# Delta-net decay matrix: TensorE products replaced by gate rows read back by DMA

## The chip, the cores and the metric

The kernel runs on one core of a Trainium2 chip. Time is device microseconds of one execution; the kernel before took 1506.51 us (median of 3 runs, 1506.06 to 1506.79). TensorE (PE) multiplies, VectorE (DVE), ScalarE (ACT) and GpSimd (POOL) work elementwise, SyncE (SP) issues DMAs; ACT and GpSimd issue DMAs too, each in line with its other instructions. Engines run their own instruction lists in order and wait for each other through semaphores.

## The reference, cut to what matters

One layer of a streaming encoder on 2,112 prompt rows with padding and 32 sample rows: projections, three groups of heads (window attention, stick-breaking attention, gated delta net), a gate and an output projection. The change touches the delta net alone. For chunks of 64 rows and four heads it needs a decay matrix from the running sum of the gates `g`:

```python
gc = jnp.cumsum(g, axis=-1)
incl = jnp.tril(jnp.ones((blk, blk), dtype=bool))
decay = jnp.exp(jnp.where(incl, gc[..., :, None] - gc[..., None, :], NEG))
a_mat = jnp.where(strict, jnp.einsum('nbhid,nbhjd->nbhij', kb, k) * decay, 0.0)
qk = jnp.einsum('nbhid,nbhjd->nbhij', q, k) * decay
```

In the kernel a tile holds two chunks, one on each half of the 128 partitions. The partition is the key row j, the free index the query row i. So an element is exp(gc[i] - gc[j]) for j <= i, else 0. `ngc`, which is -gc with the key row on the partition, goes in as the bias of the exponential; gc[i] has to be spread over the partitions, with -1e30 where j > i.

## The kernel before, in words

The stages run one after the other: `rows_and_conv` (normalisation, first projections, convolution, gates), `delta_net`, window attention, stick-breaking attention, output. Two of them matter here.

**`rows_and_conv`** ends with 36 convolution units `q` (`UNITS`) and a tail of six. Each engine's list is written out by unit. At unit 31 TensorE forms the cumulated gates of all 17 tiles in `gsum` (L753), DVE copies them negated to `cx["ngc"]` one unit later (L621).

**`delta_net`** takes 17 tiles of 128 rows (m = 0 to 16). While tile m is inverted, level by level, the state recursion of tile m-1 runs. Between these small products TensorE does the *side projection*: 17 column tiles of the large input projection times 6 row blocks, 102 units of eight pieces, three matmuls a piece (L817). `POINTS` says how many pieces stand at each of 12 places of a tile: 8 after the kq products, 5 and 4 before the first turn of X, and so on, 42 in all. Two PSUM banks take the units in turn. ACT copies a finished unit to `side_stage` (L836), SP stores it, and `products` waits for the copy of the unit two before (L814). GpSimd loads the next row block when a block's last unit is done (L848).

Around the change a tile goes so:

- GpSimd, `triangle_gates(m)` (L970): a triangle of ones times the gates `g`, to `tg`. It stands after the six level masks of tile m-1 (L1001).
- TensorE, `decay(m)`: a bf16 identity times the -1e30 mask (L1032), then a block of ones in fp32 times `tg` (L1033). It sums to gc[i] in the PSUM bank `b_dr`. The output transposes of the tile before stand ahead of it (L1135), the key products `kq` (L1049) follow.
- ACT: four exponentials, one a head, from that bank with `ngc` as bias (L1218).
- TensorE, `rows(m)`: after 24 side matmuls, four transposes of keys and values (L1038) into the same bank, hence after the exponentials.
- ACT: the value rows are copied (L1222). Then `load_tile(m+1)` issues the next tile's loads, qk_ring (L1201) and v_ring (L1202). In tile 0 three loads of `vprev` follow (L1206, L1207). Only then come the staging copies of the units that ended meanwhile (`keep_beside`, L836).
- DVE: products with the decay (L1263, L1267), then the scaled key rows and the residual. GpSimd masks the levels (L1001), and TensorE turns X (L1063).

Of the kernel before, what the change touches and what calls it, by code (L numbers as in the profile page):

```python
# [16 lines left out]
F32 = mybir.dt.float32  # L17
# [6 lines left out]
P = 128  # L24
# [38 lines left out]
M_ID, M_DT, M_A0, M_A1, M_B = 0, 128, 192, 320, 576  # L63
# [3 lines left out]
def shape_constants():  # L67

    r = np.arange(P)
    same = r[:, None] // CH == r[None, :] // CH  # L70
    cf = np.zeros((P, NCF), np.float32)
    cf[:, C_ID:C_ID + P] = np.eye(P)
    cf[:, C_TRI:C_TRI + P] = same & (r[:, None] <= r[None, :])
    cf[:, C_BLK:C_BLK + P] = same
    cf[:, C_LO:C_LO + P] = (r < CH)[:, None]
    cf[:, C_HI:C_HI + P] = (r >= CH)[:, None]
    j, i = r[:, None] % CH, np.arange(CH)[None, :]
    cf[:, C_CTRI:C_CTRI + CH] = j <= i
# [8 lines left out]
    cb[:, M_DT:M_DT + CH] = np.where(j <= i, 0, NEG)  # L87
    q, k = r[:, None], np.arange(2 * P)[None, :]
    win = np.where(q < CH, k < 3 * CH, k >= CH)
    cb[:, M_A1:M_A1 + 2 * P] = np.where(win & (k >= PAD), 0, NEG)  # L90
    cb[:, M_A0:M_A0 + P] = np.where(win[:, P:] & (k[:, :P] >= PAD), 0, NEG)
    cb[:, M_B:M_B + P] = np.where(r[None, :] < r[:, None], 0, NEG)
    return cf, cb


def stream_layer(nc, io):
    top = ExitStack()
    with top:
# [46 lines left out]
        def rows_and_conv(cx, acc, side, begun):  # L145
# [14 lines left out]
            with ExitStack() as st:  # L160
# [4 lines left out]
                def carve(size):  # L165
# [29 lines left out]
                         "conv_done sig_done silu_done squared ss_ready ss_ln rn_done normed gate_v gate_s sums out_done").split()  # L195
                (consts_in, taps_in, vectors_kept, vectors_turned, tails_turned, tails_copied, small_in, masks_in, cb_in, s0_in, zeroed, halo_zero, zero_ready, zero_out, w_high, w_low, sq_done, ln_done, rstd_done,
                 scaled, turned, kept, high, low, row_ready, row_kept, acc_ready, raw_kept, tapped, tap, halo_kept, copied, sample_tap, tail_kept, state_kept,
                 conv_done, sig_done, silu_done, squared, ss_ready, ss_ln, rn_done, normed, gate_v, gate_s, sums, out_done) = (
# [38 lines left out]
                with nc.Block() as block:  # L237
                    @block.sync
                    def _(sp):
# [79 lines left out]
                        for q in range(UNITS + NC + 1):  # L319
# [28 lines left out]
                            if UNITS - NC + 2 <= q < UNITS:  # L348
                                side.load(sp, q - (UNITS - NC))
                            for n in STORES.get(q, ()):  # L350
                                side.store(sp, n)
# [6 lines left out]
                        for i in range(2 * BT):  # L358
                            sp.wait_ge(split_out[i], 32 * len(range(i, TILES, 2 * BT)))
                        sp.wait_ge(zero_out, 64)  # L360
# [164 lines left out]
                    def _(dve):  # L525
# [114 lines left out]
                        for q in range(UNITS + NC):  # L640
# [28 lines left out]
                            if q == UNITS - 4:  # L669
                                gate_sums()  # L670
                        dve.wait_ge(gate_s, 6)
# [3 lines left out]
                    def _(pe):  # L675
# [54 lines left out]
                        for q in range(UNITS + NC):  # L730
# [19 lines left out]
                            if q == UNITS - 5:  # L750
# [3 lines left out]
                                last.then_inc(sums, 1)  # L754

# [123 lines left out]
        def delta_net(cx, side, begun):  # L879
# [6 lines left out]
            with ExitStack() as st:  # L886
# [10 lines left out]
                tg, dec, at, xt0, xc, rr, vn, oo, osq = (carve(4, CH) for _ in range(9))  # L897
                atl = carve(LEVELS, 4, CH)
# [15 lines left out]
                b_dec = b_dr[:, 0:2, :].rearrange("p a (b i) -> p (a b) i", b=2)  # L914
# [4 lines left out]
                names = ("tg_ready dec_ready dec_done rows_ready v_kept rows_kept kq_ready at_ready qk_ready level "  # L919
# [3 lines left out]
                (tg_ready, dec_ready, dec_done, rows_ready, v_kept, rows_kept, kq_ready, at_ready, qk_ready, level,  # L923
# [28 lines left out]
                with nc.Block() as block:  # L952
# [72 lines left out]
                    def _(pe):  # L1025
                        def decay(m):

                            pe.wait_ge(tg_ready, m + 1)
# [113 lines left out]
                        for m in range(TILES + 1):  # L1142
# [20 lines left out]
                            if new:  # L1163
                                decay(m)
                                kq(m)
# [17 lines left out]
                    def _(act):  # L1183
# [12 lines left out]
                        def load_tile(m):  # L1196
# [5 lines left out]
                            act.dma_start(v_ring[:, m % 2], cv[4:6, :, cols(m)].rearrange("k p t -> p k t")).then_inc(tile_in, 16)  # L1202

# [7 lines left out]
                        for m in range(TILES + 1):  # L1211
                            if m < TILES:
                                act.wait_ge(dec_ready, m + 1)
# [3 lines left out]
                                for h in range(4):  # L1217
                                    act.activation(dec[:, h, :], b_dec[:, h, :], ACT.Exp, bias=cx["ngc"][:, m, h:h + 1]).then_inc(dec_done, 1)  # L1218
# [1113 lines left out]
def build(nc, arrays):  # L2332
# [6 lines left out]
    for name, tiles in (("mix", KT), ("uT", 9), ("sz", KT), ("cv", 6)):  # L2339
        io[name] = nc.dram_tensor(name + "_scratch", (tiles, P, T), F32, kind="Internal").ap()  # L2340
    io["hs"] = nc.dram_tensor("hs_scratch", (2, KT, P, T), F32, kind="Internal").ap()
# [12 lines left out]
```

## Time and profile before

| what | value |
| --- | --- |
| runs, median of 3 | 1506.51 us |
| profiled execution: span from first to last instruction (the page gives no other time of it) | 1503.7 us |
| busy share of the span: PE / DVE / ACT / POOL | 94% / 53% / 42% / 25% |
| mean granted TensorE clock, of its full speed | 0.977 |
| `delta_net` stage | about 303 to 900 us |
| TensorE's longest wait in that stage | 7.58 us, in tile 0 |

The chain that ended last is of no use here, since the page follows it back only to the last store. So the stage is read by stretches of time, by the timeline, and by the table of waits. A duration of a matmul in the timeline is longer than the distance to the next one, since matmuls are pipelined; prices are therefore read from starts. "issue" is a wait for nothing that the profile shows. DMA issues (SPq, ACTq) are not counted as busy, but hold the engine that issues them.

### The profile page before, as it was taken

How to read it: one execution, taken by the hardware profiler on the slowest of the kernel's cores; microseconds unless marked ns; L12 is line 12 of the kernel's file. 1: busy time of each engine (PE TensorE's matmuls, PEld its weight loads, DVE VectorE, ACT ScalarE, POOL GpSimd, SP SyncE). 2: the span in 40 equal slices, each digit the busy share in tenths (PEclk: the TensorE clock that was granted, in tenths of full speed). 3: DMA queues.
4: the chain of work that ended last, by engine and by line, in shares of the span. 5: the costliest groups of instructions: out<-in, count | busy, mean ns of one | idle time of the engine just before them, and what ended most of it. 6: DMA issues, size and time to landing. Idle time of an engine off the chain costs nothing. (4 is left out here: it accounts for less than half of the span.)

```text
span 1503.7 us, 32493 instructions
## 1 busy us (share of the span) xinstructions
PE 1418.9 (94%) x13360; PEld 1189.7 (79%) x13360; DVE 790.0 (53%) x1504; ACT 636.8 (42%) x1441; POOL 376.0 (25%) x366
## 2 busy tenths in 40 slices
PE   6999999879999999999999997998998999799996
PEld 5999998868888888888888884664665766687785
DVE  5665666413334333334533325885888886545442
ACT  4454555411112212112211115884665666655551
POOL 0022223222122132222332103550002000055553
PEclk9999999989999999999999998998999999999998
DMA  8644526394443245432145616134100003566651
GB/s 242 183 130 142 157 88 173 110 204 124 130 134 97 70 115 145 129 95 72 51 121 162 178 47 184 61 115 121 44 15 1 15 28 94 159 175 189 202 168 63
DMA packets 203334, 177.93 MB, mean 118 GB/s; under 512 B 30131, under 2 KB 188984, under 8 KB 203192
## 3 DMA queue, kind: packets, MB, share of 16 engines
q1 hardware_dynamic: 154489, 118.42, 27.0%
q0 software_dynamic: 28256, 46.35, 11.0%
q10 hardware_dynamic: 20446, 11.14, 3.0%
q8 instruction: 104, 1.70, 0.5%
q14 instruction: 39, 0.31, 0.1%
HBM read 107.79 MB, written 65.59 MB: 115 GB/s over the span
## 5 line engine op out<-in xcount | busy, mean ns | idle before, releaser
L817 PE MATMUL acc<-side_rows,side_w 128*128 128x384 f32 (+2 forms) x2448 | 458.0, 335 | 15.8 <-ACT side_stage L836 7.8
L817 PEld LDWEIGHTS acc<-side_rows,side_w 128*128 128x128 f32 x2448 | 393.4, 191 | 33.2 <-ACT side_stage L836 7.9
L2047 DVE TENSOR_TENSOR_SCAN prod<-keepb,prod 128x512 f32<-128x512 f32 (+4 forms) x184 | 203.3, 1146 | 52.4 <-ACT keepb L1973 44.5
L709 PE MATMUL acc<-side_rows,side_w 128*128 128x384 f32 (+1 forms) x864 | 149.3, 330 | 0.0
L1282 DVE COPY base<-b_two 128x256 f32<-128x256 f32 x85 | 36.1, 424 | 214.0 <-PE b_two L1071 214.0
L709 PEld LDWEIGHTS acc<-side_rows,side_w 128*128 128x128 f32 x864 | 142.4, 188 | 1.9
L836 ACT ACTIVATE side_stage<-acc 128x384 f32<-128x384 f32 (+2 forms) x102 | 46.8, 461 | 210.9 <-PE acc L817 188.7
L2172 PE MATMUL b_y<-whi,mhi 128*128 128x512 f32 x272 | 108.0, 397 | 8.8 <-DVE wlo L2256 7.6
L1991 ACT ACTIVATE wt<-b_w 128x512 f32<-128x512 f32 (+5 forms) x188 | 88.1, 522 | 58.6 <-PE b_w L1905 58.4
L2172 PE MATMUL b_y<-wlo,mhi 128*128 128x512 f32 x272 | 106.6, 392 | 0.0
L2172 PE MATMUL b_y<-whi,mlo 128*128 128x512 f32 x272 | 106.4, 391 | 0.0
L1905 PE MATMUL b_w<-cf,prod 128*128 128x128 f32 (+1 forms) x624 | 88.1, 281 | 8.4 <-ACT wt L1991 5.6
L1973 ACT ACTIVATE keepb<-b_z 128x1024 f32<-128x1024 f32 (+4 forms) x92 | 79.6, 890 | 38.5 <-PE b_z L1882 19.0
L1187 ACT ACTIVATE base<-b_dr 128x256 f32<-128x256 f32 x85 | 32.5, 383 | 145.7 <-PE b_dr L1063 145.7
L1905 PEld LDWEIGHTS b_w<-cf,prod 128*128 128x128 f32 (+1 forms) x624 | 67.5, 143 | 32.6 <-issue 24.7
L1001 POOL TENSOR_TENSOR base<-base,cf 128x256 f32<-128x256 f32 x102 | 72.4, 744 | 79.4 <-DVE base L1263 79.4
L1882 PE MATMUL b_z<-reg 64*128 64x512 f32 (+3 forms) x360 | 86.8, 585 | 1.3 <-PEq L2296 1.3
L1010 POOL TENSOR_TENSOR base<-base,ors 128x256 f32<-128x256 f32 x17 | 10.4, 610 | 308.3 <-ACT ors L1236 308.3
L1920 PE MATMUL b_o<-wt,vrow 128*64 128x128 f32 x1224 | 77.9, 277 | 6.5 <-DVE reg L2057 6.5
L1920 PEld LDWEIGHTS b_o<-wt,vrow 128*64 128x64 f32 x1224 | 65.9, 137 | 15.0 <-issue 13.8
L695 PE MATMUL acc_v<-wv_hi,side_rows 128*128 128x392 f32 x272 | 74.8, 346 | 2.5 <-DVE side_rows L541 1.7
L2239 DVE TENSOR_TENSOR mlo<-mixed,mhi 128x1024 fp32r<-128x1024 f32 x15 | 43.8, 2922 | 56.8 <-ACT mhi L2201 56.8
(249 smaller groups left out, 2314.3 us busy)
## 6 DMA issues: line engine op xcount, KB each, us to landing
side_rows<-hs_scratch POOLq DMA_DIRECT2D x16, 1536.0 KB, 10.3
hs_scratch<-side_rows SPq DMA_DIRECT2D x34, 512.0 KB, 4.7
side_rows<-hs_scratch POOLq DMA_DIRECT2D x6, 1344.0 KB, 10.7
base<-in_x_prompt SPq DMA_DIRECT2D x15, 512.0 KB
mixed<-mix_scratch SPq DMA_DIRECT2D x15, 512.0 KB, 6.7
gates<-sz_scratch SPq DMA_DIRECT2D x15, 512.0 KB, 8.0
xres<-in_x_prompt SPq DMA_DIRECT2D x15, 512.0 KB
out_y_prompt<-yy POOLq DMA_DIRECT2D x15, 512.0 KB, 6.6
```

Source lines behind the costliest of these rows:

```text
L695: last = pe.matmul(acc_v[:, 0:RV], h_[:, s, k, part], w_[:, k, :], start=(k == 0 and p == 0), stop=(k == KT - 1 and p == 2))
L709: last = pe.matmul(acc[:, u % 2, 0:w], side.w[:, c, w_, k, :], h_[:, b % 2, k, 0:w], start=(k == 0 and p == 0), stop=(k == KT - 1 and p == 2))
L817: last = pe.matmul(self.acc[:, n % 2, 0:width], w[:, w_part, k, :], rows[:, row_part, k, 0:width], start=(k == 0 and i == 0), stop=(k == K ...
L836: act.activation(self.stage[:, n % 2, 0:width], self.acc[:, n % 2, 0:width], ACT.Copy).then_inc(self.staged, 1)
L1001: pool.tensor_tensor(atl[:, l], at[:, :, :], wide(lvl(l), 4), ALU.mult).then_inc(level, 1)
L1882: last = pe.matmul(b_z[0:R, s % 2, hh, 0:nk], reg[half, QS + a, q0:q0 + R], reg[half, KS + a, k0:k0 + nk], start=True, stop=not masks, ski ...
L1905: last = pe.transpose(b_w[0:kn, hh, t, 0:R], prod[0:R, hh, c0 + at:c0 + at + kn], ident[0:R, 0:R])
L1920: last = pe.matmul(b_o[hh * CH:hh * CH + CH, rowno[s] % 2, 0:R], v, wt[part, s % 4, hh, t, 0:R], start=(first and t == 0), stop=(last_ and ...
L1973: act.activation(keepb[0:R, s % 2, :, 0:nk], b_z[0:R, s % 2, :, 0:nk], ACT.Sigmoid, scale=-SCALE).then_inc(keep_ready, 1)
L1991: keep_weights(act, s - TURN, hh, lambda o, i: act.activation(o, i, ACT.Copy))
L2047: dve.tensor_tensor_scan(prod[0:R, hh, c0:c0 + nk][:, ::-1], kv, kv, prod[0:R, hh, c0 + nk:c0 + nk + 1], ALU.mult, ALU.bypass).then_inc(pr ...
L2172: last = pe.matmul(b_y[:, s, cols], m_[:, s, k, :], w_[:, k, cols], start=(k == 0 and p == 0), stop=(k == KT - 1 and p == 2))
```

## The change

The cumulated gates are written to memory once, one row of 128 values per tile and head. In `rows_and_conv`, TensorE transposes `ngc` (68 columns) at unit 33, DVE negates it into a free buffer at unit 34, SP stores it to `gc` at unit 35. In `delta_net`, `load_tile` has ACT issue two more loads, one per half of the partitions: each spreads four rows of 64 values over 64 partitions of `gc_ring`. GpSimd adds the mask (0 or -1e30), which now stands in `cf` where the triangle of ones was, and ACT takes the exponentials from that sum in SBUF. The two products of `decay` are gone. The half of the diff that moves instructions:

```diff
+                            if q == UNITS - 1:
+                                sp.wait_ge(decay_kept, 1)
+                                sp.dma_start(io["gc"], hf[0:W4, 0, :]).then_inc(decay_out, 16)
...
+                            if q == UNITS - 2:
+                                dve.wait_ge(decay_turned, 1)
+                                dve.wait_ge(low, TILES)
+                                dve.tensor_scalar(hf[0:W4, 0, :], tp[0:W4, 1, 0, :], -1.0, None, ALU.mult).then_inc(decay_kept, 1)
...
+                            if q == UNITS - 3:
+                                pe.wait_ge(gate_v, 9)
+                                pe.transpose(tp[0:W4, 1, 0, :], flat(cx["ngc"]), ident).then_inc(decay_turned, 1)
...
                         def triangle_gates(m):
                             if m:
-                                pool.wait_ge(dec_ready, m)
-                            pool.tensor_tensor(tg[:, :, :], wide(cf[:, C_CTRI:C_CTRI + CH], 4),
-                                               cx["g"][:, m, :].unsqueeze(2).to_broadcast([P, 4, CH]), ALU.mult).then_inc(tg_ready, 1)
+                                pool.wait_ge(dec_done, 4 * m)
+                            pool.wait_ge(gc_in, 32 * m + 32)
+                            pool.tensor_tensor(tg[:, :, :], gc_ring[:, m % 2], wide(cf[:, C_CTRI:C_CTRI + CH], 4), ALU.add).then_inc(tg_ready, 1)
...
-                        def decay(m):
-
-                            pe.wait_ge(tg_ready, m + 1)
+                        def rows(m):
                             if m:
                                 pe.wait_ge(rows_kept, m)
                                 pe.wait_ge(xh_kept, NL * m)
-                            pe.matmul(b_dec, identb, wide(cb[:, M_DT:M_DT + CH], 4), start=True, stop=False)
-                            pe.matmul(b_dec, cf[:, C_BLK:C_BLK + P], tg[:, :, :], start=False, stop=True).then_inc(dec_ready, 1)
-
-                        def rows(m):
-                            pe.wait_ge(dec_done, 4 * m + 4)
...
                             act.dma_start(v_ring[:, m % 2], cv[4:6, :, cols(m)].rearrange("k p t -> p k t")).then_inc(tile_in, 16)
+                            if m >= 2:
+                                act.wait_ge(tg_ready, m - 1)
+                            for c in range(2):
+                                act.dma_start(gc_ring[part(c), m % 2], io["gc"][4 * m:4 * m + 4, part(c)].unsqueeze(0).to_broadcast([CH, 4, CH])).then_inc(gc_in, 16)
...
-                                act.wait_ge(dec_ready, m + 1)
+                                act.wait_ge(tg_ready, m + 1)
...
-                                    act.activation(dec[:, h, :], b_dec[:, h, :], ACT.Exp, bias=cx["ngc"][:, m, h:h + 1]).then_inc(dec_done, 1)
+                                    act.activation(dec[:, h, :], tg[:, h, :], ACT.Exp, bias=cx["ngc"][:, m, h:h + 1]).then_inc(dec_done, 1)
```

Where a tile begins on TensorE, before (L1135 the output transposes, L1032 and L1033 decay, L1049 kq, L817 side matmuls, L1038 keys and values):

```order
L1135 MATMUL b_s<-cf,base 128x128 x2
L1032 MATMUL b_dr<-cb 128x256
L1033 MATMUL b_dr<-base,cf 128x256
L1049 MATMUL b_two<-qk_ring 64x128 x8
L817 MATMUL acc<-side_rows,side_w 128x384 x24
L1038 MATMUL b_dr<-cf,qk_ring 128x128 x2
L1038 MATMUL b_dr<-cf,v_ring 128x128 x2
```

and now, in the changed kernel's line numbers (L1138 the output transposes, L1052 kq, L827 side matmuls, L1041 keys and values):

```order
L1138 MATMUL b_s<-cf,base 128x128 x2
L1052 MATMUL b_two<-qk_ring 64x128 x8
L827 MATMUL acc<-side_rows,side_w 128x384 x24
L1041 MATMUL b_dr<-cf,qk_ring 128x128 x2
L1041 MATMUL b_dr<-cf,v_ring 128x128 x2
```

The two decay products are gone and nothing else changes its place.

On ACT, from the end of tile 1 to the first turn of tile 2, before (L1246 and L1248 outputs copied and stored, L1218 exponentials, L1222 value rows, L1201 and L1202 the next tile's loads, L836 staging copies, L1187 X turned):

```order
L1246 ACTIVATE base<-b_s 128x256
L1248 DMA mix_scratch<-base 128x2x128
L1218 ACTIVATE base<-b_dr,cx_ngc 128x64 x4
L1222 ACTIVATE base<-b_dr 128x256
L1201 DMA qk_ring<-cv_scratch 128x4x128
L1202 DMA v_ring<-cv_scratch 128x2x128
L836 ACTIVATE side_stage<-acc 128x384 x2
L1187 ACTIVATE base<-b_dr 128x256
```

and now (L1224 the exponentials, which read `tg` in `base`; L1208 the two loads of the gate rows):

```order
L1252 ACTIVATE base<-b_s 128x256
L1254 DMA mix_scratch<-base 128x2x128
L1224 ACTIVATE base<-base,cx_ngc 128x64 x4
L1228 ACTIVATE base<-b_dr 128x256
L1203 DMA qk_ring<-cv_scratch 128x4x128
L1204 DMA v_ring<-cv_scratch 128x2x128
L1208 DMA gc_ring<-gc_scratch 64x4x64 x2
L846 ACTIVATE side_stage<-acc 128x384 x2
L1189 ACTIVATE base<-b_dr 128x256
```

The two issues stand between the tile loads and the staging copies, in every tile but the last.

## Rows read from the trace of the kernel before

**Rows 1.** Stretch table, tile 1: start:end, length, busy PE, PEld, DVE, ACT, POOL, clock, DMA

```profile
346.00:378.00 32.00, 32.00 (x402) 28.75 (x401) 12.22 (x38) 6.01 (x18) 8.10 (x11) 1.00 0.33 90
```

**Rows 2.** Waits of PE from 346 to 885: total us, times, longest

```profile
PE b_s L1121 <- DVE base L1321: 2.7, 3, 1.6
...
PE acc L817 <- ACT side_stage L836: 0.2, 1, 0.2
```

**Rows 3.** Timeline, a tile's edge: start, duration, engine, line, idle before and its releaser

```profile
521.84 0.38 PE L1135 MATMUL b_s<-cf,base 128*128 128x128 f32 x2
...
522.06 0.27 PE L1032 MATMUL b_dr<-cb 128*128 128x256 bf16 x1
...
522.70 0.67 PE L1049 MATMUL b_two<-qk_ring 64*64 64x128 f32 x16
523.18 0.93 ACT L1218 ACTIVATE base<-b_dr,cx_ngc 128x64 f32<-128x64 f32 x4 [0.54 <-PE b_dr L1033]
...
523.29 4.45 PE L817 MATMUL acc<-side_rows,side_w 128*128 128x384 f32 x24
```

**Rows 4.** Timeline, same tile, value rows and state reads

```profile
527.80 0.38 PE L1038 MATMUL b_dr<-cf,v_ring 128*128 128x128 f32 x2
...
528.11 0.73 PE L1098 MATMUL b_s<-cx_S,qk_ring 64*64 64x64 f32 x16
```

**Rows 5.** Lines L1201 and L1202: issue time in ns, minimum/median/maximum

```profile
L1201 ACTq DMA_DIRECT2D qk_ring<-cv_scratch x17: 365/366/461, 302.9 to 819.5; - x17
...
L1202 ACTq DMA_DIRECT2D v_ring<-cv_scratch x17: 518/531/592, 303.4 to 819.8; - x17
```

**Rows 6.** Timeline, tile 3 after the value rows

```profile
418.75 0.53 ACTq L1202 DMA_DIRECT2D v_ring<-cv_scratch  x1
...
418.84 5.05 PE L817 MATMUL acc<-side_rows,side_w 128*128 128x384 f32 x27
...
419.38 0.49 ACT L836 ACTIVATE side_stage<-acc 128x384 f32<-128x384 f32 x1 [0.70 <-PE b_s L1098]
```

**Rows 7.** Timeline, tile 2 after the value rows

```profile
384.37 4.95 PE L817 MATMUL acc<-side_rows,side_w 128*128 128x384 f32 x27
384.91 0.49 ACT L836 ACTIVATE side_stage<-acc 128x384 f32<-128x384 f32 x1 [0.71 <-PE b_s L1098]
```

**Rows 8.** Timeline, tile 0

```profile
310.59 0.67 PE L1049 MATMUL b_two<-qk_ring 64*64 64x128 f32 x16 [1.10 <-DMA v_ring<-cv_scratch]
...
311.88 0.39 ACT L1222 ACTIVATE base<-b_dr 128x256 f32<-128x256 f32 x1 [1.43 <-PE b_dr L1038]
...
312.86 9.45 ACTq L1206 DMA_DIRECT2D vprev<-vrow  x2
...
322.35 0.62 ACTq L1207 DMA_DIRECT2D vprev<-vrow  x1
...
323.62 1.33 PE L817 MATMUL acc<-side_rows,side_w 128*128 128x384 f32 x3 [7.58 <-ACT side_stage L836]
```

**Rows 9.** Page, groups: count, busy us, mean ns, idle before and releaser

```profile
L1010 POOL TENSOR_TENSOR base<-base,ors 128x256 f32<-128x256 f32 x17 | 10.4, 610 | 308.3 <-ACT ors L1236 308.3
```

**Rows 10.** Timeline, end of the stage before

```profile
271.61 15.82 PE L817 MATMUL acc<-side_rows,side_w 128*128 128x224 f32 x120 [5.33 <-ACT raw L429]
```

**Rows 11.** DMA queues, 316 to 318 (q0 GpSimd's, q10 ACT's): packets, MB, share

```profile
q0 software_dynamic: 323, 0.43, 72.3%
q10 hardware_dynamic: 460, 0.24, 53.2%
```

**Rows 12.** DMA queues, 314 to 316

```profile
q10 hardware_dynamic: 58, 0.03, 8.1%
```

**Rows 13.** Page, first line

```profile
span 1503.7 us, 32493 instructions
```

**Rows 14.** Stretch table, tile 5

```profile
498.00:502.00 4.00, 3.67 (x18) 3.55 (x18) 1.07 (x4) 0.00 (x0) 0.00 (x0) 0.51 0.99 237
502.00:506.00 4.00, 4.00 (x49) 3.26 (x48) 1.30 (x5) 0.81 (x2) 0.00 (x0) 0.64 0.38 122
```

More of the change, by code:

```diff
@@ L61 @@
 NCF = C_EPS + 2
-M_ID, M_DT, M_A0, M_A1, M_B = 0, 128, 192, 320, 576
+M_ID, M_A0, M_A1, M_B = 0, 128, 256, 512
 NCB = M_B + 128
@@ L77, in shape_constants @@
     j, i = r[:, None] % CH, np.arange(CH)[None, :]
-    cf[:, C_CTRI:C_CTRI + CH] = j <= i
+    cf[:, C_CTRI:C_CTRI + CH] = np.where(j <= i, 0, NEG)
     cf[:, C_CID:C_CID + CH] = j == i
@@ L86, in shape_constants @@
     cb[:, M_ID:M_ID + P] = np.eye(P)
-    cb[:, M_DT:M_DT + CH] = np.where(j <= i, 0, NEG)
     q, k = r[:, None], np.arange(2 * P)[None, :]
@@ L194, in rows_and_conv @@
                          "scaled turned kept high low row_ready row_kept acc_ready raw_kept tapped tap halo_kept copied sample_tap tail_kept state_kept "
-                         "conv_done sig_done silu_done squared ss_ready ss_ln rn_done normed gate_v gate_s sums out_done").split()
+                         "conv_done sig_done silu_done squared ss_ready ss_ln rn_done normed gate_v gate_s sums out_done decay_turned decay_kept decay_out").split()
                 (consts_in, taps_in, vectors_kept, vectors_turned, tails_turned, tails_copied, small_in, masks_in, cb_in, s0_in, zeroed, halo_zero, zero_ready, zero_out, w_high, w_low, sq_done, ln_done, rstd_done,
                  scaled, turned, kept, high, low, row_ready, row_kept, acc_ready, raw_kept, tapped, tap, halo_kept, copied, sample_tap, tail_kept, state_kept,
-                 conv_done, sig_done, silu_done, squared, ss_ready, ss_ln, rn_done, normed, gate_v, gate_s, sums, out_done) = (
+                 conv_done, sig_done, silu_done, squared, ss_ready, ss_ln, rn_done, normed, gate_v, gate_s, sums, out_done, decay_turned, decay_kept, decay_out) = (
                      sem(n, st) for n in names)
@@ L359, in _ @@
                             sp.wait_ge(split_out[i], 32 * len(range(i, TILES, 2 * BT)))
+                        sp.wait_ge(decay_out, 16)
                         sp.wait_ge(zero_out, 64)
@@ L897, in delta_net @@
                 tg, dec, at, xt0, xc, rr, vn, oo, osq = (carve(4, CH) for _ in range(9))
+                gc_ring = sb("gc_ring", [P, 2, 4, CH], st=st)
                 atl = carve(LEVELS, 4, CH)
@@ L913, in delta_net @@
                 b_xh = b_dr[:, 0:2, :]
-                b_dec = b_dr[:, 0:2, :].rearrange("p a (b i) -> p (a b) i", b=2)
                 b_s = pb("b_s", [P, 2, 512], st)
@@ L918, in delta_net @@
                 b_vn = pb("b_vn", [P, 2, 4, HD], st)
-                names = ("tg_ready dec_ready dec_done rows_ready v_kept rows_kept kq_ready at_ready qk_ready level "
+                names = ("tg_ready gc_in dec_done rows_ready v_kept rows_kept kq_ready at_ready qk_ready level "
                          "xt0_ready x_turned xh_kept y_ready y_kept z_ready x_new xt_ready ks_ready r_ready vn_ready vn_kept "
@@ L922, in delta_net @@
                          "onorm_in out_done o_part tile_in o_stored").split()
-                (tg_ready, dec_ready, dec_done, rows_ready, v_kept, rows_kept, kq_ready, at_ready, qk_ready, level,
+                (tg_ready, gc_in, dec_done, rows_ready, v_kept, rows_kept, kq_ready, at_ready, qk_ready, level,
                  xt0_ready, x_turned, xh_kept, y_ready, y_kept, z_ready, x_new, xt_ready, ks_ready, r_ready, vn_ready, vn_kept,
@@ L1163, in _ @@
                             if new:
-                                decay(m)
                                 kq(m)
@@ L2340, in build @@
         io[name] = nc.dram_tensor(name + "_scratch", (tiles, P, T), F32, kind="Internal").ap()
+    io["gc"] = nc.dram_tensor("gc_scratch", (4 * TILES, P), F32, kind="Internal").ap()
     io["hs"] = nc.dram_tensor("hs_scratch", (2, KT, P, T), F32, kind="Internal").ap()
```

## The prediction

> **What bounds the kernel now.** I read the stretch table first, one stretch per tile of the delta-net stage. In a tile of 32.0 us TensorE is busy for all 32.0 us [rows 1]. After the first tile it waits only for short moments: 2.7 us in three waits for DVE and 0.2 us for one staging copy [rows 2]. So in tiles 1 to 16 a matmul taken out is worth its own time, and a new wait of TensorE costs its own length. The second view is the timeline at a tile's edge, for the price of the products that go [rows 3, 4]. The third is ACT after it has copied the value rows, because ACT issues the new loads just there [rows 5 to 7]. The fourth is the first tile, the one place where TensorE stands still: 7.58 us, for a staging copy that queues on ACT behind the `vprev` loads [rows 8].
>
> **What goes.** At the tile's edge the last transpose pair starts at 521.84, the decay products at 522.06, the kq products at 522.70 [rows 3]. Without decay, kq starts one pair's length (0.22) and one change of operation after the transposes. That change costs 528.11 - 527.80 - 0.22 = 0.09, as from the value-row pair to the state reads [rows 4]. So kq starts at 522.15, or 0.55 earlier; I take 0.54. Nothing else of kq is late: its tile was loaded a tile ahead. For tiles 1 to 16 that is 16 x 0.54 = 8.6 us off the path. Tile 0 gains nothing, since its kq waits for the v_ring load anyway [rows 8]. `rows` no longer waits for the exponentials, but it never did in effect: 24 side matmuls of 4.45 us stand before it and the exponentials take 0.93 [rows 3].
>
> **What is moved and hidden.** The four exponentials read SBUF now. They started at 523.18 [rows 3], behind ACT's copy and store of the outputs, and still stand behind these. So they stay where they are and DVE behind them too, while TensorE comes 0.5 earlier; what waits for DVE, the first turn of X, stands behind 24 and 27 side matmuls, over 9 us [rows 3, 6]. GpSimd adds a mask where it multiplied before: one operation on the same 128 x 256 tile for another: a few tenths either way at most, value 0, since GpSimd has room. New is that it waits for its gate rows. Behind it on GpSimd stand the next block's row loads and, later, the output scaling, before which GpSimd is idle for 308.3 us in all [rows 9]. The row loads come some 4 us later, but are wanted only six units on, each of 24 side matmuls or 4.45 us [rows 3]. In the stage before, the turned gates need one transpose, one DVE copy and one store. TensorE idles there for 5.33 us, two units after the new transpose, while it waits for ACT [rows 10]: value 0, bounds 0 and +0.5.
>
> **What is added on the path: two more issues on ACT.** They stand behind the qk and v loads, ahead of the staging copies. A first issue of a burst holds ACT 0.37, the next 0.53 [rows 5]; the copy starts 0.10 after the last one ends (418.75 + 0.53, then 419.38) [rows 6]. I take 2 x 0.53 = 1.06 (bounds 0.74, both as short as a first one, and 1.24, both as long as the 0.62 of the last `vprev` issue [rows 8]). Who waits? A unit's products need the copy of the unit two before. A unit is eight pieces of three matmuls and a tile takes 42 pieces, so the unit's edge shifts by two pieces per tile and comes back every four tiles:
> - Tiles 3, 7, 11, 15: six matmuls after the value rows a new unit begins. In tile 3 these end at 418.84 + 6 x 0.175 = 419.89, the copy at 419.38 + 0.49 = 419.87 [rows 6]. Slack is nil, so each pays 1.06: 4.2 us.
> - Tiles 2, 6, 10, 14: twelve matmuls, about 2.0 us. In tile 2 that is 384.37 + 2.0 = 386.4 against a copy done at 385.40 [rows 7]: slack 0.95, each pays 0.1 to 0.2, together 0.6.
> - In the others the new unit begins 18 or 24 matmuls later, and they pay nothing.
>
> [...]
>
> **Tile 0.** ACT was free of the exponentials early and copied the value rows at 311.88, then issued up to 322.97, the second `vprev` issue alone until 322.3 [rows 8]. Now GpSimd first waits for the gate rows. They queue behind qk and v, which land near 310.5 (kq starts at 310.59 on that load). The 2 x 64 x 4 = 512 pieces at 230 a microsecond (460 in 2 us, [rows 11]) are 2.2 us, part of it beside the others: I take 312.0. Mask 0.6 (GpSimd's scaling of the same tile [rows 9]), exponentials 0.93: the copy comes at 313.6, 1.7 later. The second `vprev` issue is held while the queue works. From 314 to 316 it moved 58 pieces [rows 12], from 316 to 322.3 some 6.3 x 230, together about 1,500; of these 768 were tile 1's qk and v. Now 512 more stand ahead: 2,010 pieces, 8.7 us. The flow began some 4 us after the issue at 311.88; allowing 2 to 4 after that at 313.6, the issue ends at 324.3 to 326.3, 2.0 to 4.0 later: value 3.0. GpSimd's row loads also wait for the mask now, go out at 312.6 and run beside these pieces; the 230 is measured with such loads beside them. Outer bounds: +1.0 (the two issues alone) and +8: copy 1.7, issues 1.1, pieces 2.2 later in full, and the queue at three quarters of its rate beside the row loads, 8.7 to 11.6.
>
> **Sum.** -8.6 + 4.2 + 0.6 + 3.0 = -0.8 us on a span of 1503.7 [rows 13]. The runs' median, 1506.51, is 2.8 above that span, and I leave that as it is: 1505.7. Within 0.2%, or 3.0 us, a measurement of this kernel cannot tell a change from none.
>
> **Rivals.**
> - *The issues are cheap.* At 0.37 each, tiles 3 to 15 pay 4 x 0.74 = 3.0, tiles 2 to 14 nothing, tile 0 1.0: -8.6 + 4.0 = -4.6, or 1501.9. For it: 0.37 is seen for a load of twice as many pieces. Against: any second issue in a row took 0.53.
> - *The clock falls.* TensorE's granted clock was 0.51, near the lower level of 1.2 GHz, for 498 to 502 and 0.64 for the next 4 us [rows 14], after a wait of 1.6 (the longest of three [rows 2]) among small products; the shorter waits of the same group were not followed by it. The new waits of about 1.1 in tiles 3, 7, 11 and 15 lie between. Each fall costs 0.49 x 4 + 0.36 x 4 = 3.4. From two falls on the kernel is slower: -0.8 + 6.8 = +6.0, or 1512.5. Against: wide matmuls surround the new waits.
> - *Tile 0 is held longer.* At its upper bound, with the row loads ahead, +8 in place of 3.0: +4.2, or 1510.7. For it: the first pieces of tile 1's loads were already late by 2 us beside such a load. Against: at 316 to 318 the two shared the engines [rows 11].
> - *The change does not free the edge of the tile*, kq then waiting for the last inverse level of the tile before: +7, or 1513. TensorE shows no wait there now [rows 2], and comes only 0.5 earlier, so hardly.
>
> **How the numbers follow.** Chances: no change (the sum) 0.47; cheap issues 0.28; the clock 0.12; tile 0 0.10; edge not freed 0.03. So faster 0.28, same 0.47, slower 0.25. Predicted 1505.7. The sum's own range, from its bounds of issue and tile 0, is 1502.5 to 1509.5. To hold eight in ten I go down past the cheap-issue case, 1501.5, and up past the tile 0 case, 1511.5.
>
> **What would show it.** The edge: in every tile from 1 on, kq starts 0.3 after the output transposes' start, not 0.86. The issues: on ACT four in a row, the new two near 0.53, and the staging copy 1.06 later relative to the value-row copy. TensorE's waits for the staging copy: some 1.1 in tiles 3, 7, 11 and 15, near 0.1 in 2, 6, 10 and 14, none in the rest. The first tile: a TensorE stall of 10 to 11 us for 7.58. The granted clock at its upper level after those waits. The prediction is wrong if the gap of the first tile does not grow, if the new waits are missing or spread over all tiles, or if DVE or GpSimd shows up as what TensorE waits for.

## The result and the profile after

The changed kernel takes 1509.29 us (median of 7 runs, 1507.01 to 1510.02) beside 1505.14 for the kernel before (7 runs). The ratio on record is 1.0035 with a 95% interval of 1.0025 to 1.0046, so 5.3 us slower (3.8 to 6.9); the two medians alone are 4.2 apart. The prediction was 1505.7 and most likely no change. The time lies within its range, but the kernel became slower, to which it gave a chance of 0.25.

First line of the page of the changed kernel, 4.4 us over [rows 13]:

```profile
span 1508.1 us, 32447 instructions
```

The tile's edge, timeline of the changed kernel (columns as in [rows 3]):

```profile
523.87 0.38 PE L1138 MATMUL b_s<-cf,base 128*128 128x128 f32 x2
...
524.18 0.67 PE L1052 MATMUL b_two<-qk_ring 64*64 64x128 f32 x16
```

kq starts 0.31 after the output transposes; in [rows 3] it was 0.86. This is the gain, and tiles 1 to 16 all have it.

ACT's issues in the changed kernel (ns, minimum/median/maximum), the answer to [rows 5], with the new line L1208:

```profile
L1203 ACTq DMA_DIRECT2D qk_ring<-cv_scratch x17: 366/366/460, 304.5 to 822.4; - x17
```
```profile
L1204 ACTq DMA_DIRECT2D v_ring<-cv_scratch x17: 520/531/1248, 305.0 to 822.8; - x17
```
```profile
L1208 ACTq DMA_DIRECT2D gc_ring<-gc_scratch x34: 581/631/1649, 305.6 to 823.9; - x34
```

A gate-row issue holds ACT 0.63, not 0.53. The two together take 1.25 in most tiles, and the staging copy, which started 1.09 after the value-row copy, now starts 2.38 after it. Now tile 3 after the value rows, where [rows 6] had no gap:

```profile
421.16 0.38 ACT L1228 ACTIVATE base<-b_dr 128x256 f32<-128x256 f32 x1 [3.41 <-PE b_dr L1041]
421.22 0.37 ACTq L1203 DMA_DIRECT2D qk_ring<-cv_scratch  x1
...
421.62 0.90 ACTq L1204 DMA_DIRECT2D v_ring<-cv_scratch  x1
...
421.71 1.31 PE L827 MATMUL acc<-side_rows,side_w 128*128 128x384 f32 x6
...
422.55 1.25 ACTq L1208 DMA_DIRECT2D gc_ring<-gc_scratch  x2
...
423.90 0.87 ACT L846 ACTIVATE side_stage<-acc 128x384 f32<-128x384 f32 x2 [2.36 <-PE acc L827]
...
424.54 1.63 PE L827 MATMUL acc<-side_rows,side_w 128*128 128x384 f32 x8 [1.52 <-ACT side_stage L846]
```

Read it from the bottom. TensorE stops after six side matmuls and waits 1.52 for the staging copy. That copy has had its data for long (`<-PE acc`, 2.36 idle), but ACT was issuing until 423.80. The table of TensorE's waits in tiles 1 to 15, which answers [rows 2], shows that only this wait is new:

```profile
PE acc L827 <- ACT side_stage L846: 6.3, 5, 1.5
PE b_s L1124 <- DVE base L1327: 2.7, 3, 1.6
```

0.2 us in one wait have become 6.3 in five: at 424.54, 566.99, 700.55 and 825.28 (tiles 3, 7, 11, 15) and at 792.91 (tile 14). Tile 0, the answer to [rows 8]:

```profile
310.99 0.67 PE L1052 MATMUL b_two<-qk_ring 64*64 64x128 f32 x16 [0.48 <-DMA v_ring<-cv_scratch]
...
312.51 0.73 POOL L981 TENSOR_TENSOR base<-gc_ring,cf 128x256 f32<-128x256 f32 x1 [6.96 <-DMA gc_ring<-gc_scratch]
...
313.19 1.81 POOL L858 DMA_DIRECT2D side_rows<-hs_scratch  x2
...
314.25 0.36 ACT L1228 ACTIVATE base<-b_dr 128x256 f32<-128x256 f32 x1
314.25 1.37 ACTq L1208 DMA_DIRECT2D gc_ring<-gc_scratch  x2
...
315.65 6.99 ACTq L1212 DMA_DIRECT2D vprev<-vrow  x2
...
322.67 3.71 ACTq L1213 DMA_DIRECT2D vprev<-vrow  x1
...
327.03 1.33 PE L827 MATMUL acc<-side_rows,side_w 128*128 128x384 f32 x3 [10.60 <-ACT side_stage L846]
```

The stall is 10.60 (7.58 before). The gate rows land at 312.51, the value rows are copied 3.26 after kq (1.29 before), and the `vprev` issues end at 326.4.

Taken tile by tile from one kq start to the next, the two profiles of the changed kernel (the second is of the first experiment) differ from the kernel before as follows. One edge of -0.54 lies in each of tiles 0 to 15.

| tiles | first profile, us | second profile, us |
| --- | --- | --- |
| 0 | +3.20 | +3.43 |
| 3, 7, 11, 15 | +1.12, +0.72, +2.35, +0.79 | +1.67, +0.73, +0.72, +0.78 |
| 2, 6, 10, 14 | -0.18, -0.18, -0.18, +0.76 | -0.17, -0.18, -0.18, +0.97 |
| 5 | -1.94 | -1.89 |
| 1, 4, 8, 9, 12, 13 | -0.44 to -0.58 | -0.36 to -0.58 |
| all 17 (tile 16 differs by less than 0.05) | +3.25 | +2.75 |

### The profile page after: what moved, and what is told of

Same layout as the page of the kernel before. It is cut to its first block and busy times, and to the rows that moved or that the text cites. A ratio compares the mean times of both kernels' runs of the same rounds, so it can differ in the third digit from the quotient of the medians.

```text
span 1508.1 us, 32447 instructions
## 1 busy us (share of the span) xinstructions
PE 1414.2 (94%) x13310; PEld 1185.7 (79%) x13310; DVE 795.5 (53%) x1505; ACT 638.9 (42%) x1441; POOL 378.9 (25%) x366
## 5 line engine op out<-in xcount | busy, mean ns | idle before, releaser
L827 PE MATMUL acc<-side_rows,side_w 128*128 128x384 f32 (+2 forms) x2448 | 461.1, 336 | 26.6 <-ACT side_stage L846 17.0
L827 PEld LDWEIGHTS acc<-side_rows,side_w 128*128 128x128 f32 x2448 | 394.7, 192 | 45.8 <-issue 14.6
L1979 ACT ACTIVATE keepb<-b_z 128x1024 f32<-128x1024 f32 (+4 forms) x92 | 79.8, 890 | 39.1 <-PE b_z L1888 19.9
L1020 POOL TENSOR_TENSOR base<-base,ors 128x256 f32<-128x256 f32 x17 | 10.4, 610 | 267.4 <-ACT ors L1242 267.4
L2245 DVE TENSOR_TENSOR mlo<-mixed,mhi 128x1024 fp32r<-128x1024 f32 x15 | 47.5, 3170 | 52.9 <-ACT mhi L2207 52.9
```

The source lines that it names most:

```text
L827: last = pe.matmul(self.acc[:, n % 2, 0:width], w[:, w_part, k, :], rows[:, row_part, k, 0:width], start=(k == 0 and i == 0), stop=(k == K ...
L1979: act.activation(keepb[0:R, s % 2, :, 0:nk], b_z[0:R, s % 2, :, 0:nk], ACT.Sigmoid, scale=-SCALE).then_inc(keep_ready, 1)
L2245: dve.tensor_tensor(mlo[:, s], gated_tile(n, s), mhi[:, s].bitcast(F32), ALU.subtract).then_inc(m_lo, 1)
```

## The experiments

Theory A: the time is lost because ACT issues the gate rows ahead of the staging copies. Theory B: it is lost by GpSimd waiting for the rows and by the traffic. Theory C: it is lost in the stage before. All times are medians, with the ratio on record to the kernel before, run beside them on the same chip (its medians: 1503.73, 1504.11 and 1503.14 in the three comparisons); this ratio is not the quotient of the medians.

### The changed kernel again, and the additions of the stage before alone

> The changed kernel once more, beside the others of this comparison. Theory A (the two issues on ACT ahead of the staging copies cost more than the removed products give back): +4 to +7 us, and the same tiles pay: a TensorE wait for the staging copy of 1.0 to 1.6 in tiles 3, 7, 11 and 15, of 10 to 11 in tile 0. Theory C (the start of the delta-net stage moved by accident, 304.5 for 302.9 us): the stage begins within 0.5 us of the kernel before, and the loss is 2 to 4 us.

1508.58 us, ratio 1.0026 (1.0012 to 1.0039), so +3.9 us (1.8 to 5.9). The waits stand in the same tiles (1.08 to 2.03, and 10.98 in tile 0); the 2.03 of tile 3 is above the 1.6 expected, since its v_ring issue took 1.41. The stage begins at 304.71 again, 1.8 late, so theory C was not yet out.

The second kernel is the one before plus these lines (semaphores and waits left out), whose store nothing reads:

```diff
+                            if q == UNITS - 1:
+                                sp.wait_ge(decay_kept, 1)
+                                sp.dma_start(io["gc"], hf[0:W4, 0, :]).then_inc(decay_out, 16)
...
+                                dve.tensor_scalar(hf[0:W4, 0, :], tp[0:W4, 1, 0, :], -1.0, None, ALU.mult).then_inc(decay_kept, 1)
...
+                                pe.transpose(tp[0:W4, 1, 0, :], flat(cx["ngc"]), ident).then_inc(decay_turned, 1)
```

> The kernel before with only the additions of the stage before: the gates transposed, negated and stored, nothing reads them. Theory A: 0, within 1 us, and the delta-net stage begins at 302.9 to 303.5. Theory C (these additions hold the stage before up, through the transpose or the store): +1.5, the delta-net stage beginning at 304.4.

1503.03 us, ratio 1.0000 (0.9988 to 1.0011); the stage begins at 303.28. Theory C is out: the additions cost nothing that can be measured. The late start is scatter. With the same additions the stage begins anywhere from 300.7 to 304.7 in the profiles of these experiments.

### The loads without the gain

The kernel before with the store, and with ACT's two loads into a ring that nothing reads:

```diff
                             act.dma_start(v_ring[:, m % 2], cv[4:6, :, cols(m)].rearrange("k p t -> p k t")).then_inc(tile_in, 16)
+                            if m >= 2:
+                                act.wait_ge(gc_in, 32 * (m - 1))
+                            for c in range(2):
+                                act.dma_start(gc_ring[part(c), m % 2], io["gc"][4 * m:4 * m + 4, part(c)].unsqueeze(0).to_broadcast([CH, 4, CH])).then_inc(gc_in, 16)
```

> The kernel before with the store of the gates and the two loads per tile on ACT, which nothing reads; the decay products stay. Theory A (ACT's issues): the whole price and none of the gain, the loss of the changed kernel plus the 8.6 of the edges: +11 to +14 us; TensorE waits for the staging copy about 1.3 in tiles 3, 7, 11 and 15, up to 0.5 in 2, 6, 10 and 14, and 2 to 3 more than 7.58 in tile 0. Theory B (GpSimd's wait for the gate rows, and the row loads and exponentials behind it, cost the time): the loads alone cost little, +0 to +4.

1512.14 us, ratio 1.0069 (1.0051 to 1.0087): +10.4 us (7.7 to 13.1). Neither GpSimd nor the exponentials wait for gate rows here, and still the loss is there. TensorE's waits from tile 1 on:

```profile
PE acc L828 <- ACT side_stage L847: 5.8, 6, 1.5
```

Theory A, a little under its number: tile 0 costs only +0.51 where 2 to 3 were expected. So the two issues and their 512 pieces do not by themselves lengthen tile 0 as in the changed kernel.

### The same loads behind the staging copies

```diff
                             act.dma_start(v_ring[:, m % 2], cv[4:6, :, cols(m)].rearrange("k p t -> p k t")).then_inc(tile_in, 16)
+
+                        def load_gates(m):
                             if m >= 2:
                                 act.wait_ge(tg_ready, m - 1)
...
                         load_tile(0)
+                        load_gates(0)
...
                                 for l in range(1, 5):
                                     keep_turned(m, l)
+                                    if l == 1 and m + 1 < TILES:
+                                        load_gates(m + 1)
```

> The changed kernel with the two loads of the next tile's gate rows still issued by ACT, but after the staging copies and the first turn of X (its l = 1), no longer ahead of them; tile 0's stay where they are. Theory A (the place of the issues on ACT is what costs): TensorE's waits for the staging copy in tiles 2, 3, 6, 7, 10, 11, 14 and 15 go, the 8.6 of the edges stay, tile 0 keeps at most the 3 of the changed kernel: -5 to -9 us against the kernel before. Theory B (GpSimd's wait for the rows and the loads' traffic): the rows now come later still, so the time is that of the changed kernel or worse: +4 to +8.

1495.96 us, ratio 0.9940 (0.9919 to 0.9962): -9.0 us (5.7 to 12.2 faster), the far end of what theory A expected. Same engine, same number of issues, same bytes; only the place on ACT's list differs, and the sign turns. Tile 3 of this kernel:

```profile
418.17 0.38 ACT L1231 ACTIVATE base<-b_dr 128x256 f32<-128x256 f32 x1 [3.41 <-PE b_dr L1041]
418.24 0.37 ACTq L1203 DMA_DIRECT2D qk_ring<-cv_scratch  x1
...
418.63 1.25 ACTq L1204 DMA_DIRECT2D v_ring<-cv_scratch  x1
...
419.98 0.87 ACT L846 ACTIVATE side_stage<-acc 128x384 f32<-128x384 f32 x2 [1.43 <-issue]
...
420.62 3.88 PE L827 MATMUL acc<-side_rows,side_w 128*128 128x384 f32 x21 [0.58 <-ACT side_stage L846]
```

The copy follows the v_ring issue at once. (That issue is long here, as in some other profiles of tile 3; see the last section.) Tiles 6 to 15 are each 0.51 to 0.57 shorter than before, the edge and nothing else. In tile 5 this profile gains 2.87 more, by the clock (see the part on the prediction). And theory B is out by GpSimd's own waits in this kernel:

```profile
POOL base L981 <- DMA gc_ring<-gc_scratch: 136.7, 17, 17.0
```

52.4 us of waiting for gate rows in the changed kernel have become 136.7, at a gain of time.

### Another issuer

The loads go out from SP, tile 0's and 1's at the start of the stage (a function of its own, which SP calls between its stores, with a semaphore for each half of the ring; cut to the loads):

```diff
+                            for c in range(2):
+                                sp.dma_start(gc_ring[part(c), m % 2], io["gc"][4 * m:4 * m + 4, part(c)].unsqueeze(0).to_broadcast([CH, 4, CH])).then_inc(gc_in2[m % 2], 16)
...
-                            for c in range(2):
-                                act.dma_start(gc_ring[part(c), m % 2], io["gc"][4 * m:4 * m + 4, part(c)].unsqueeze(0).to_broadcast([CH, 4, CH])).then_inc(gc_in, 16)
```

> The changed kernel with the gate rows' loads issued by SP, tile 0's and tile 1's at the start of the stage. Theory A: no wait of tiles 2, 3, 6, 7 and so on, 8.6 gained at the edges. Tile 0: the rows no longer queue behind qk and v on ACT's queue, so if its loss is the late value-row copy (kq to copy 3.26 us where it was 1.29), the stall falls to 8 to 9 us, and the whole is -7 to -9; if its loss is GpSimd's row loads that run beside the vprev pieces, the stall stays at 10 and more and the whole is -5 to -6. Theory B: +3 to +6.

1495.48 us, ratio 0.9946 (0.9927 to 0.9964): -8.1 us (5.4 to 11.0 faster). Tile 0's stall is 8.79. Both as theory A has it; moving the issue off ACT is worth no more than moving it down ACT's list.

### Fewer and more issues

Gate rows for four tiles at once, in tiles 0, 4, 8 and 12, and for tile 0 alone (the ring has nine slots):

```diff
+                            if m % 4 == 1:
+                                for c in range(2):
+                                    act.dma_start(gc_ring[part(c), 4 * (m // 4 % 2):4 * (m // 4 % 2) + 4],
+                                                  io["gc"][4 * m:4 * m + 16, part(c)].unsqueeze(0).to_broadcast([CH, 16, CH]).rearrange("r (t h) i -> r t h i", h=4)).then_inc(gc_in, 16)
```

> The changed kernel, but gate rows are loaded for tile 0 alone and then for four tiles at once, in tiles 0, 4, 8 and 12, where the staging copy has time to spare. Theory A: the waits of tiles 2, 3, 6, 7, 10, 11, 14 and 15 go, the 8.6 of the edges stay, tile 0 still pays 3 and more, since two larger loads are issued there: -3 to -6 us against the kernel before. Theory B (GpSimd's wait for rows and the loads' traffic cost the time): as many bytes move and GpSimd's wait stays, so the loss stays: +3 to +6. Theory C (accident of the stage before): +3 to +5.

1498.82 us, ratio 0.9969 (0.9957 to 0.9981): -4.7 us (2.9 to 6.5 faster), as theory A has it. Of the waits for the staging copy in tiles 4 to 15 only the 0.24 is left that the kernel before has as well, and tile 0 is 6.10 longer. (The profile is of the longest of the ten runs, 1506.69, so its tiles are read and not its total.)

One issue a tile, rows of both chunks to all 128 partitions; GpSimd adds the mask in two halves:

```diff
+                            act.dma_start(gc_ring[:, m % 2], io["gc"][4 * m:4 * m + 4, :].unsqueeze(0).to_broadcast([P, 4, P])).then_inc(gc_in, 16)
```

> The changed kernel with one issue a tile: the rows of both chunks go to all 128 partitions (512 pieces of 512 bytes, twice the bytes, as many pieces), and GpSimd adds the mask in two halves, one after the other. Theory A: the copy comes some 0.6 earlier, tiles 3, 7, 11 and 15 lose about 0.6 in place of 1.3 each, 2, 6, 10 and 14 nothing, tile 0 still some 3: -8.6 + 2.4 + 3.0 = -3, so -2 to -4 us against the kernel before. Were an issue's time set by its bytes or its partitions, the one would last 1.2 and the time be the changed kernel's, +4 to +5.

1502.67 us, ratio 0.9989 (0.9974 to 1.0003): -1.7 us (from 3.9 faster to 0.5 slower). That is just short of the -2 to -4 expected, cannot be told from the kernel before, and is faster than the changed kernel. Its issue:

```profile
L1213 ACTq DMA_DIRECT2D gc_ring<-gc_scratch x17: 477/478/1576, 301.9 to 816.6; - x17
```

0.48 for twice the bytes. With this load it is the number of issues that costs, not the bytes they move. The Trainium skill (DMA: Bandwidth & Descriptors, Rules for kernel authors) also advises one transfer over 128 partitions in place of two over halves, for another reason, that both halves share the same engines; what is seen here is ACT's time, 0.48 for 1.25.

Four issues a tile, two heads each:

```diff
                             for c in range(2):
-                                act.dma_start(gc_ring[part(c), m % 2], io["gc"][4 * m:4 * m + 4, part(c)].unsqueeze(0).to_broadcast([CH, 4, CH])).then_inc(gc_in, 16)
+                                for h in (0, 2):
+                                    act.dma_start(gc_ring[part(c), m % 2, h:h + 2], io["gc"][4 * m + h:4 * m + h + 2, part(c)].unsqueeze(0).to_broadcast([CH, 2, CH])).then_inc(gc_in, 16)
```

> The changed kernel with the same gate rows in four issues a tile, each of two heads on one partition half, where it has two. Theory A (ACT held by the issues ahead of the staging copies): two more issues of about 0.63 put the copy 1.25 later, so tiles 3, 7, 11 and 15 lose 1.25 more each, 2, 6, 10 and 14 the same, since their slack is used up, tile 0 a little: +10 on the changed kernel's +3.9 to +5.3, so +13 to +16 us against the kernel before. Theory B (GpSimd's wait and the bytes, which are the same): +4 to +5.

1530.76 us, ratio 1.0177 (1.0157 to 1.0198): +26.6 us (23.6 to 29.8). The sign is theory A's, the size nearly twice what I expected. Tile 3:

```profile
425.56 2.55 ACTq L1209 DMA_DIRECT2D gc_ring<-gc_scratch  x4
...
428.21 0.87 ACT L846 ACTIVATE side_stage<-acc 128x384 f32<-128x384 f32 x2 [4.21 <-issue]
...
428.85 4.40 PE L827 MATMUL acc<-side_rows,side_w 128*128 128x384 f32 x15 [3.36 <-ACT side_stage L846]
```

The expected part is there: waits in tiles 3, 7, 11, 15 grow by 6.0 in all, in 2, 6, 10, 14 by 5.4. Two parts I had missed. Six more tiles now wait (0.28 to 1.16 each, together 4.3), because 2.55 of issues exhausts their slack as well. And TensorE's clock falls after longer waits. The stretch table of this kernel in tile 15 (columns as in [rows 14]; the wait of 2.65 ends at 846.72):

```profile
844.00:848.00 4.00, 1.35 (x5) 1.31 (x5) 0.98 (x2) 0.83 (x2) 0.26 (x1) 0.75 0.54 157
848.00:852.00 4.00, 4.00 (x15) 4.00 (x14) 0.00 (x0) 0.00 (x0) 2.49 (x3) 0.50 0.48 108
```

0.50 of 2.4 GHz is the lower level, 1.2. From the first kq to the last this kernel takes 25.5 more than the changed one, and its waits for the staging copy are 16.0 more in sum (33.0 and 17.0). Most of the rest is such falls: over tiles 3, 5, 11, 14 and 15 the granted clock averages 0.96, 0.91, 0.95, 0.95 and 0.91, in the changed kernel 1.00, 0.95, 0.95, 1.00 and 1.00. What it holds back, (1 - clock) times the tile's length, comes to some 8.6 more (an estimate). This profile is of the longest of the five runs, 1535.25, so its falls may be more than usual.

### Tile 0

GpSimd's first row loads ahead of the mask, as in the kernel before:

```diff
-                        triangle_gates(0)
                         for step, end in enumerate(side.step_end):
                             if end <= begun:
                                 side.load_rows(pool, step)
+                        triangle_gates(0)
```

> The changed kernel, but in tile 0 GpSimd issues its first row loads ahead of the mask, as the kernel before does, so that they no longer wait for the gate rows. If tile 0's loss (kq to TensorE going on, 16.0 us where it was 13.0) is from these row loads running beside the vprev pieces, it falls to 14 to 15, and the time is +2 to +4 against the kernel before; if it is from the late value-row copy and the gate rows' pieces alone, it stays at 16 (or grows, the gate rows now landing behind the row loads): +4 to +6.

1505.91 us, ratio 1.0022 (1.0009 to 1.0035): +3.3 us (1.4 to 5.3). In runs that can't be told from the changed kernel's +3.9; in the profile it can. kq to TensorE going on takes 13.55 us, where the changed kernel has 16.04 and 14 to 15 were expected from the row loads, although the value-row copy is later still (5.15 after kq):

```profile
324.19 1.33 PE L827 MATMUL acc<-side_rows,side_w 128*128 128x384 f32 x3 [8.12 <-ACT side_stage L846]
```

The stalls of the kernels with `vprev` on ACT line up by two things, whether the row loads start late (2 to 3 after kq, and not some 6 before it) and whether tile 1's gate rows (512 pieces) queue ahead of `vprev`:

| | row loads early | row loads late |
| --- | --- | --- |
| no gate rows ahead | 7.58 (before), 7.37 (additions of the stage before) | 8.24 (late issues) |
| 512 pieces ahead | 7.92 (loads alone), 8.12 (rows first) | 10.60, 10.98 (changed), 11.02 (one issue), 10.96 (four issues) |

Either alone costs 0.3 to 0.7, both cost 3.0 to 3.4. Two kernels fit neither column: 8.79 with the loads on SP, whose row loads start beside kq, and 13.19 with grouped loads, which put 2,048 pieces ahead. Why the two things don't simply add is not shown.

`vprev` issued by GpSimd, in the kernel before:

```diff
+                            for to in (slice(1, 113), slice(113, P)):
+                                pool.dma_start(vprev[to, :, :], vrow[to.start - 1:to.stop - 1, :, bcols]).then_inc(prev_in, 16)
...
-                            for to in (slice(1, 113), slice(113, P)):
-                                act.dma_start(vprev[to, :, :], vrow[to.start - 1:to.stop - 1, :, bcols]).then_inc(prev_in, 16)
```

> The kernel before, with the three vprev loads issued by GpSimd in tile 0 instead of ACT. If the first tile's stall is ACT held by the vprev issues, as both theories have it, the 7.58 us go: -6.5 to -7.6, unless GpSimd is held in ACT's place and its masks or row loads come late, which would leave -2 to +2.

1493.77 us, ratio 0.9925 (0.9902 to 0.9947): -11.3 us (8.0 to 14.7 faster), more than the stall and more than the 6.5 to 7.6 expected. GpSimd on the same three loads that held ACT for 10.1 us [rows 8]:

```profile
317.40 1.89 POOL L975 DMA_DIRECT2D vprev<-vrow  x2
319.27 0.55 POOL L976 DMA_DIRECT2D vprev<-vrow  x1
```

It is held 2.4 us. Tile 0 shrinks by 9.30, not 7.58, because TensorE's clock had been low after the stall; another 2.87 of this profile lies in tile 5, which the edit does not touch. The stretch table of the kernel before, and then of this one:

```profile
320.00:324.00 4.00, 0.38 (x1) 0.39 (x2) 0.00 (x0) 0.87 (x2) 0.00 (x0) 0.57 1.14 221
324.00:328.00 4.00, 4.00 (x42) 2.95 (x42) 0.61 (x2) 0.38 (x1) 0.00 (x0) 0.57 1.13 193
```
```profile
320.00:324.00 4.00, 4.00 (x51) 3.42 (x50) 0.84 (x2) 0.88 (x2) 0.00 (x0) 1.00 1.06 257
324.00:328.00 4.00, 4.00 (x50) 3.42 (x49) 0.85 (x2) 0.38 (x1) 0.00 (x0) 1.00 1.03 218
```

The same edit in the changed kernel, its gate-row issues left in place:

> The changed kernel with the vprev loads issued by GpSimd, so without tile 0's stall, the gate rows' issues left ahead of the staging copies. Theory A: the kernel with late issues and vprev on GpSimd plus what tiles 2, 3, 6, 7, 10, 11, 14 and 15 pay, 8 to 9 us; against the kernel before -9 to -12. Theory B: as that kernel, -17 to -20.

1495.22 us, ratio 0.9940 (0.9923 to 0.9956): -9.0 us (6.6 to 11.6 faster), as theory A has it. The five waits of tiles 3 to 15 stay, 6.8 us in all.

### Both mended

The late issues and `vprev` on GpSimd, by the two diffs above.

> Both: the gate rows' loads late on ACT, and the vprev loads on GpSimd. Theory A: the edges' 8.6 and the stall of tile 0 (10.6 in the changed kernel) both go, against the kernel before -8.6 and about -7: -14 to -16 us. If GpSimd is held by the vprev loads, or the late gate rows hold it: -6 to -10.

1484.65 us (1483.47 to 1486.72), ratio 0.9868 (0.9847 to 0.9889): -19.9 us (16.7 to 23.0 faster), the fastest version and more than the 14 to 16 expected. TensorE's waits for the staging copy are down to 0.40 in tile 3 and 0.24 in tile 11. Against the kernel just above, the place of the two issues is worth some 11 us by the runs. The two profiles are 12.3 apart: 7.9 of it lie between the first and the last kq, 4.3 in the stages behind, which the edit does not touch, and these are not explained.

## Why the prediction was wrong, step by step

| term of the sum | predicted | first profile | second profile |
| --- | --- | --- | --- |
| 16 edges | -8.6 | -8.6 | -8.6 |
| tiles 3, 7, 11, 15 | +4.2 | +7.1 | +6.1 |
| tiles 2, 6, 10, 14 | +0.6 | +2.4 | +2.6 |
| tile 0 | +3.0 | +3.7 | +4.0 |
| other tiles | 0 | -1.4 | -1.2 |
| sum | -0.8 | +3.2 | +2.8 |

(Each tile's difference from the table above, plus 0.54 where an edge lies in it.) The step that failed is the price of the two issues, "I take 2 x 0.53 = 1.06": they took 1.25 and put the staging copy 1.29 later. With that price alone the sum would be +1.2, so it is half of the miss; the other half is terms that the sum had at nothing (long v_ring issues, the clock).

- **The edge** was right to the hundredth. What was called hidden is hidden after tile 0: exponentials, DVE, mask and GpSimd's waits cost nothing there.
- **The issues** were right in place and in mechanism, and mis-sized. A load of gate rows took 0.63, the two 1.25, a little over the upper bound of 1.24. The nearest row was the wrong model: 0.53 is the price of v_ring's load, and this one has another shape (64 partitions, four rows of 64 values each); as a third issue of 128 partitions it took 0.48, so it is not its place in the burst. Tiles 2, 6 and 10 each pay 0.36 for a copy 1.29 later, so their slack is 0.93, near the 0.95 predicted; predicted to be paid were 0.1 to 0.2. From price alone come +0.9 in tiles 3 to 15 and +1.1 in tiles 2 to 14. In tiles 3 and 14 the v_ring issue itself also took 0.90 and 1.25 in place of 0.53: +1.1 more, which the gate rows' own price does not explain (see the last section).
- **Issue rivals.** "The issues are cheap" was wrong; no form of the gate-row load, alone or with others, took 0.37. The Trainium skill (Perfetto Trace Analysis, DMA Instruction — HWDGE) says that the sequencer is free for its next instruction only after all descriptors have been generated; the 1.25 and 2.55 for two and four agree.
- **Tile 0.** The stall was 10.60, inside "10 to 11". The working was half right: the copy came 1.97 later (1.7 predicted), but later copy and gate-row pieces, on which the sum went, cost under 0.7 without the late row loads. These I had as the rival. So the 3.0 came out in part by luck: its two terms need a third, which was counted at nothing. After the longer stall TensorE also runs slow for longer, +0.7.
- **The clock.** The rival of two falls did not come; one fall did. In tile 11 the clock fell after a wait of 1.53 in one profile and not in the other, after the same wait. The 21 matmuls that follow it, in the first profile and in the second:

```profile
700.55 4.21 PE L827 MATMUL acc<-side_rows,side_w 128*128 128x224 f32 x21 [1.53 <-ACT side_stage L846]
```
```profile
701.71 2.58 PE L827 MATMUL acc<-side_rows,side_w 128*128 128x224 f32 x21 [1.53 <-ACT side_stage L846]
```

  That is 1.6 lost. Three more profiles with the same wait of 1.53 (loads alone, rows first, `vprev` on GpSimd in the changed kernel) have no fall there, so the change brought the wait, and the fall came in one of five. In tile 5, where the kernel before had run at 0.51 and 0.64 [rows 14], 1.4 came back. This is not the change's own: with the additions of the stage before alone tile 5 gains 1.4 too, with late issues and in the kernel before with `vprev` on GpSimd 2.87 beside any edge.

  The runs list a mean granted clock as well: 0.974 and 0.975 in 7 and 11 runs of the changed kernel, 0.977 in 25 of the kernel before. As (1 - clock) times the time that is 3.5 to 5.3 us more held back (an estimate). Tile 0 has 3.4 of it (0.82 over 38.7 us, 0.90 over 35.5), much of it while TensorE stands still anyway. So elsewhere the clock took between nothing and 2 us, and the runs do not settle it closer.
- The sum of the misses: 0.9 + 1.1 + 1.1 (issues) + 1.6 - 1.4 (clock) + 0.7 (tile 0) = 4.0, which takes -0.8 to +3.2. The start of the stage (+0.4 at the first kq) and the stages behind it (+0.7) bring the profile to +4.4. The experiments on the issues (late, -9.0, four, +26.6) carry the main part by runs; the split of the miss, the clock's share and the 0.4 and 0.7 are read from single profiles.
- Two numbers of the prediction don't follow from its terms. "The sum's own range", 1502.5 to 1509.5, is 1501.9 to 1512.0 by the bounds given (issues 0.74 and 1.24, tile 0 +1.0 and +8). An edge not freed gives -0.8 + 8.6 = +7.8, not +7. Besides, the base of 1506.51 was high: the kernel before had 1505.14 over seven runs and about 1503.7 beside the experiments, so that the time lies in the range says little.

The judgement was also at fault: a gain of 8.6 and costs of 7.8 were set against each other, and the costs' own bounds reached further up than down. A sum of that kind deserved more weight on slower.

## What to carry to other kernels

A DMA issue is an instruction of the engine that issues it: count it at that engine's place in the list, with what stands behind it, and put loads for the next tile behind the copies that another engine waits for. The same two issues a tile cost some 8 us by the profiles and 10 to 11 by the runs ahead of the staging copies (loads alone; the last two kernels), and under 1 us some 5 us later in the tile. And a slack is used up once: with four issues a tile for two, what tiles 1 to 16 pay (edges taken out) grew from 8.2 us to 32.3, some 8.6 of it by the clock; even without that it is nearly three times as much, not twice.

## What the runs showed of the hardware that I had not expected

- The length of an issue does not follow its bytes: 0.63 for 256 pieces of 256 bytes (64 KB over 64 partitions), 0.48 for 512 pieces of 512 bytes over 128 partitions, and on SP 0.62 for the first form.
- The same `vprev` loads held ACT for 10.1 us and GpSimd for 2.4.
- A stall costs more than its length: 7.58 us of standing still cost 9.3, since the clock was still at 0.57 in the stretch of 4 us behind it.
- The long v_ring issues of tiles 3 and 14 (0.90 and 1.25) begin just after a packet on the queue that the profile calls instruction. In the changed kernel, from 789.1 to 789.6:

```profile
q8 instruction: 1, 0.02, 12.8%
```

  The issue began at 789.64. In the other tiles' 0.5 us before that issue no such packet is seen. In all the profiles taken together, 35 issues of tile loads or gate rows behind tile 0 lasted over 0.8 us. Each lies beside such a packet, and 32 of them end 0.38 to 0.42 after the packet does. The place moves with the code: in the profile with rows first the gate-row issues are the long ones, in that of the kernel before none is. That ACT waits for its own code there is very likely; no experiment tried it.
